# Router logits from rows and weights split into a rounded upper part and a remainder

## The edit

Each router operand becomes a pair of rounded values (`F32R`): an upper part and what is left of it. For the rows, ScalarE's copy now writes the upper part, and VectorE subtracts it from PSUM (`lower_h2T`); for the weights, VectorE does it once ahead of the loop. The upper rows multiply upper and lower weights side by side (72 columns), the lower rows the upper weights alone (36 columns). VectorE adds the two halves of 36 columns before the choices. TensorE now waits for `h2T_lo_done`. The router's weights move to the area of `srow`, so their load also waits for `out_misc`.

```diff
+        h2T_hi = pack("h2T_hi", [KD, P], F32R)
+        wr_parts = pack("wr_parts", [KD, 2, NR], F32R)
...
+        pack = Pack(SROW, SROW + 12 * DA)
+        h2T_lo = pack("h2T_lo", [KD, P], F32R)
+        wr = pack("wr", [KD, NR])
...
             sp.wait_ge(pv_done, LAST_FAR)
+            sp.wait_ge(out_misc, 16 * 4)
...
                     if p >= 1:
-                        pe.wait_ge(h2T_copied, 2 * p)
+                        pe.wait_ge(h2T_lo_done, 2 * p)
                         pe.wait_ge(lg_used, p)
...
-                    pe.wait_ge(h2T_copied, 2 * p + 1)
-                if pair == 2:
-                    if p < NT - 1:
-                        pe.wait_ge(h2T_copied, 2 * p + 2)
-                    else:
-                        pe.wait_ge(h2T_last, 1)
+                if pair % 2 == 0:
+                    pe.wait_ge(h2T_lo_done, 2 * p + pair // 2 + 1)
                 for k in range(2 * pair, 2 * pair + 2):
-                    ins = mm(bank(4)[0:w, 0:NR], h2T[:, k, 0:w], wr[:, k, :],
-                             start=(k == 0), stop=(k == KD - 1))
+                    mm(bank(4)[0:w, 0:2 * NR], h2T_hi[:, k, 0:w], wr_parts[:, k, :, :].rearrange("p a n -> p (a n)"),
+                       start=(k == 0), stop=False, skip_group_check=True)
+                    ins = mm(bank(4)[0:w, 0:NR], h2T_lo[:, k, 0:w], wr_parts[:, k, 0, :],
+                             start=False, stop=(k == KD - 1), skip_group_check=True)
...
-                    nc.scalar.copy(h2T[:, 4 * half:4 * half + 4, 0:w],
+                    nc.scalar.copy(h2T_hi[:, 4 * half:4 * half + 4, 0:w],
...
-                lg = bank(4)[0:w, 0:NR]
+                lg = r_lg[0:w, :]
...
                 dve.wait_ge(lg_ready, p + 1)
+                vec.tensor_reduce(lg, bank(4)[0:w, 0:2 * NR].rearrange("p (a n) -> p n a", a=2), X, ALU.add).then_inc(lg_used, 1)
+                dve.wait_ge(lg_used, p + 1)
...
+            def lower_h2T(p, half):
+
+                w = rows(turn[p])
+                k = slice(4 * half, 4 * half + 4)
+                vec.tensor_tensor(h2T_lo[:, k, 0:w], bank(4 + half)[:, 0:4 * w].rearrange("p (k t) -> p k t", k=4),
+                                  h2T_hi[:, k, 0:w].bitcast(F32), ALU.subtract).then_inc(h2T_lo_done, 1)
...
-            vec.tensor_tensor(wr, wr, gffn_k.unsqueeze(2).broadcast_to([P, KD, NR]), ALU.mult).then_inc(wr_ready, 1)
+            step(vec.tensor_tensor(wr, wr, gffn_k.unsqueeze(2).broadcast_to([P, KD, NR]), ALU.mult))
+            step(vec.tensor_copy(wr_parts[:, :, 0, :], wr))
+            vec.tensor_tensor(wr_parts[:, :, 1, :], wr, wr_parts[:, :, 0, :].bitcast(F32), ALU.subtract
+                              ).then_inc(wr_ready, 1)
...
-                    residual(p, 0)
+                    dve.wait_ge(h2T_copied, 2 * p - 1)
+                    lower_h2T(p - 1, 0)
+                    residual(p, 0, (0,))
+                    dve.wait_ge(h2T_copied, 2 * p)
+                    lower_h2T(p - 1, 1)
+                    residual(p, 0, (1,))
...
+            dve.wait_ge(h2T_copied, 2 * NT - 1)
+            lower_h2T(NT - 1, 0)
             dve.wait_ge(h2T_ready, 2 * NT)
-            vec.tensor_copy(h2T[:, 4:8, :], bank(5).rearrange("p (k t) -> p k t", k=4)).then_inc(h2T_last, 1)
+            step(vec.tensor_copy(h2T_hi[:, 4:8, :], bank(5).rearrange("p (k t) -> p k t", k=4)))
+            lower_h2T(NT - 1, 1)
             recip_ffn(NT - 1)
```

More of the change, by code:

```diff
@@ L207, in program @@
         h2 = [pack(f"h2_{s}", [D]) for s in range(2)]
-        h2T = pack("h2T", [KD, P])
-        rt_end = Pack(pack.next, MISC + 28672)
-        pack = Pack(MISC + 28672, END)
+        h2T_hi = pack("h2T_hi", [KD, P], F32R)
+        wr_parts = pack("wr_parts", [KD, 2, NR], F32R)
         gffn = pack("gffn", [D])
+        rt_end = Pack(pack.next, END)
+        pack = Pack(SROW, SROW + 12 * DA)
+        h2T_lo = pack("h2T_lo", [KD, P], F32R)
+        wr = pack("wr", [KD, NR])
         gffn_k = pack("gffn_k", [KD])
-        wr = pack("wr", [KD, NR])
         rbias = pack("rbias", [NR])
@@ L226, in program @@
         r_top1, r_top2 = (rt(f"r_top{i}", [NE]) for i in (1, 2))
+        r_lg = rt("r_logits", [NR])
         r_e4 = rt("r_is_group", [NGRP])
@@ L385, in program @@
         wr_ready = sem("wr_ready")
-        h2T_last = sem("h2T_last")
+        h2T_lo_done = sem("h2T_lo_done")
         class Flow:
@@ L1873, in choose_first @@
                 dve.wait_ge(lg_ready, p + 1)
+                vec.tensor_reduce(lg, bank(4)[0:w, 0:2 * NR].rearrange("p (a n) -> p n a", a=2), X, ALU.add).then_inc(lg_used, 1)
+                dve.wait_ge(lg_used, p + 1)
                 vec.scalar_tensor_tensor(out=r_g[0:w, t, :], in0=lg[:, 0:NGRP], scalar=scale, in1=rbias[0:w, 0:NGRP],
                                          op0=ALU.mult, op1=ALU.add)
-                vec.scalar_tensor_tensor(out=r_le[0:w, :], in0=lg[:, NGRP:NR], scalar=scale, in1=rbias[0:w, NGRP:NR],
-                                         op0=ALU.mult, op1=ALU.add).then_inc(lg_used, 1)
-                dve.wait_ge(lg_used, p + 1)
+                step(vec.scalar_tensor_tensor(out=r_le[0:w, :], in0=lg[:, NGRP:NR], scalar=scale,
+                                              in1=rbias[0:w, NGRP:NR], op0=ALU.mult, op1=ALU.add))
                 step(vec.tensor_reduce(gm, r_g[0:w, t, :], X, ALU.max))
```

## The computation

```python
tok = jnp.concatenate([_rmsnorm(hp, norm_ffn[layer]).reshape(B * S, D),
                       _rmsnorm(hs, norm_ffn[layer]).reshape(DB * DS, D)], axis=0)
...
lg = jnp.matmul(x, w_rg, preferred_element_type=jnp.float32) + b_rg    
p_group = jax.nn.softmax(lg, axis=-1)
g_sel = jnp.argmax(lg, axis=-1)
le = (jnp.matmul(x, w_re, preferred_element_type=jnp.float32) + b_re)
...
top_v, top_i = lax.top_k(le_sel, TOP_K)
```

## Where the time went without the edit

| | before |
|---|---|
| median of 3 runs | 1166.84 us (1164.52 to 1167.87) |
| profiled execution | 1167.5 us |
| its span in the profile | 1165.7 us |
| TensorE busy (PE) | 1133.7 us, 97% |
| VectorE busy (DVE) | 826.3 us, 71% |
| ScalarE busy (ACT) | 640.2 us, 55% |
| share of the chain that ended last | PE 93%, DVE 3% |
| stage 513 to 528 us of the span: PE, DVE, ACT busy | 15.00, 13.03, 4.85 us |
| granted clock in that stage, as a share of full | 1.00 |

### One profiled run, no edit

The page is one execution under the profiler, slowest core; times in us unless marked ns, Lnnn a source line. Parts: engine busy times, 40 slices in busy tenths (PEclk is TensorE's granted clock), DMA queues, the critical chain, the costliest instruction groups (busy, mean ns, idle before and its releaser), DMA issues.

```text
span 1165.7 us, 17492 instructions
## 1 busy us (share of the span) xinstructions
PE 1133.7 (97%) x7026; PEld 885.9 (76%) x7026; DVE 826.3 (71%) x1172; ACT 640.2 (55%) x796; POOL 103.7 (9%) x130
## 2 busy tenths in 40 slices
PE   7999999999999999999999999999999999999994
PEld 6999999999867668887677777777777777777761
DVE  5314434312387648887898898898898888988976
ACT  7221330211078722334577777777777777777744
POOL 1002110012000000000130100101100111001010
PEclk9999999999999989998999999999999999999998
DMA  8216464333050051114899999999999999999777
GB/s 251 61 47 193 128 238 165 108 109 109 14 171 20 26 220 73 73 73 162 331 405 394 384 398 384 386 396 383 385 389 384 387 392 384 388 388 376 308 264 291
DMA packets 77941, 292.54 MB, mean 251 GB/s; under 512 B 9689, under 2 KB 34393, under 8 KB 52962
## 3 DMA queue, kind: packets, MB, share of 16 engines
q1 hardware_dynamic: 66178, 259.78, 58.8%
q0 software_dynamic: 11680, 31.62, 8.2%
HBM read 270.09 MB, written 33.77 MB: 261 GB/s over the span
## 4 chain that ended last, share of the span: by engine, by line
PE 93%; DVE 3%; DMA 1%; ACT 1%; issue 1%; SPq 0%; POOL 0%; DVEq 0%; POOLq 0%; ACTq 0%
PE psum L1187 10%; PE psum L1185 10%; PE psum L1186 10%; PE psum L854 8%; PE psum L856 8%; PE psum L855 8%; PE psum L1214 5%; PE psum L1216 5%; PE psum L1215 5%; PE psum L989 3%; PE psum L991 3%; PE psum L990 3%; PE psum L1174 2%; PE psum L939 2%; PE psum L955 1%; PE psum L933 1%
## 5 line engine op out<-in xcount | busy, mean ns | idle before, releaser
L854 PE MATMUL psum<-h_hi,w_hi 128*128 128x344 f32 (+2 forms) x576 | 185.8, 323 | 3.1 <-DVE h_lo L1681 3.0
L856 PE MATMUL psum<-h_hi,w_lo 128*128 128x344 f32 (+2 forms) x576 | 184.0, 319 | 0.0
L855 PE MATMUL psum<-h_lo,w_hi 128*128 128x344 f32 (+2 forms) x576 | 183.9, 319 | 0.0
L2112 DVE TENSOR_TENSOR w_down_lo<-w_down,w_down_hi 128x2048 fp32r<-128x2048 f32 x62 | 139.3, 2288 | 44.9 <-ACT w_down_hi L1504 44.9
L2112 DVE TENSOR_TENSOR w_gate_lo<-w_gate,w_gate_hi 128x2048 fp32r<-128x2048 f32 x64 | 143.8, 2288 | 16.3 <-ACT w_gate_hi L1504 15.0
L2112 DVE TENSOR_TENSOR w_up_lo<-w_up,w_up_hi 128x2048 fp32r<-128x2048 f32 x64 | 143.7, 2287 | 2.8
L1504 ACT CAST w_gate_hi<-w_gate 128x2048 fp32r<-128x2048 f32 x64 | 119.3, 1919 | 1.7 <-DMA w_gate<-in_w_gate 1.7
L1504 ACT CAST w_up_hi<-w_up 128x2048 fp32r<-128x2048 f32 x64 | 119.5, 1921 | 1.0 <-DMA w_up<-in_w_up 1.0
L1504 ACT CAST w_down_hi<-w_down 128x2048 fp32r<-128x2048 f32 x62 | 115.1, 1905 | 0.0
L854 PEld LDWEIGHTS psum<-h_hi,w_hi 128*128 128x128 f32 x576 | 108.2, 188 | 5.5 <-DVE h_lo L1681 3.9
L856 PEld LDWEIGHTS psum<-h_hi,w_lo 128*128 128x128 f32 x576 | 108.3, 188 | 0.0
(11 more groups left out here) (287 smaller groups left out, 1926.0 us busy)
## 6 DMA issues: line engine op xcount, KB each, us to landing
w_gate<-in_w_gate SPq DMA_DIRECT2D x64, 1024.0 KB, 16.8
w_up<-in_w_up SPq DMA_DIRECT2D x64, 1024.0 KB, 16.7
w_down<-in_w_down SPq DMA_DIRECT2D x64, 1024.0 KB, 15.5
w_raw<-in_w_in SPq DMA_DIRECT2D x24, 512.0 KB, 4.0
y_tile<-y_rows SPq DMA_DIRECT2D x16, 512.0 KB, 10.6
kv<-in_cache_k POOLq DMA_DIRECT2D x24, 256.0 KB, 4.4
kv<-in_cache_v POOLq DMA_DIRECT2D x24, 256.0 KB, 4.8
x_tile<-in_x_prompt SPq DMA_DIRECT2D x8, 512.0 KB, 5.3
```

Source lines behind the costliest of these rows:

```text
L854: mm(ps, wh[:, k, :], h_hi[:, k, cols], start=(k == 0), stop=False)
L855: mm(ps, wh[:, k, :], h_lo[:, k, cols], start=False, stop=False)
L856: ins = mm(ps, wl[:, k, :], h_hi[:, k, cols], start=False, stop=(k == KD - 1))
L2112: vec.tensor_tensor(dst[:, part, :], src[:, part, :], hi[:, part, :].bitcast(F32), ALU.subtract).then_inc(split, 1)
```

## A guess before measuring

TensorE, running without a gap in the projection stage, was taken as the bound: 1166.8 us before, plus 8 for waits in six tiles and 1.8 after the last projection, gave 1176.6 us, range 1170.5 to 1180.5.

## On the chip

The edit cost 1.3% of the run time.

The changed kernel took 1180.57 us (median of 4 runs, 1178.55 to 1184.65) beside 1165.76 us for the kernel before (4 runs): a ratio of 1.0131, 95% interval 1.0109 to 1.0153. That is 14.8 us slower, and 0.07 us above the range given.

What follows compares the result with a forecast made beforehand.

Steps and rivals of the forecast that it cites:

- the wait: At a tile's first router product: TensorE waits about 1.4 us for VectorE's subtraction, in each of six tiles.
- tail: After the last projection, in the serial chain of the choices: two subtractions and two small sums add about 1.8 us.
- Six waits: Projection stage: TensorE's delay at the first router product returns in six tiles, 8.4 us, less some overlap, say 8.
- The new products: Router products between the projection's matmuls: 0.13 us each, as the old ones; TensorE's own gain put at zero.
- The rival: Router products cost a third: some 0.3 us saved on each of 36 pairs, 10.8 us, ending at 1166 us; faster 0.05.
- starting time: Whole kernel before the change: taken as 1166.8 us, to which the added times were summed.

## Looking back

### Why the prediction was right about the wait and too low in its sum

- **The main cause.** TensorE, without a gap in this stage before, now waits in six tiles for a subtraction on VectorE: 7.8 us of waits, 1.36 us in a full period, all released by that subtraction. The prediction had this, with its place: the first router product of each of the six tiles was forecast to start some 1.4 us late, since the subtraction stands behind 3.1 us of square sums and what follows them in VectorE's order. With the first half's subtraction moved ahead of them, and no work taken away, the kernel took 1172.6 us instead of 1181.2 us.
- **The step that failed: a late start was charged with its own length alone.** The sum of waits and tail held no term for TensorE's clock, and gave no reason for leaving it out. All three profiles of the change have stretches at 1.2 GHz in a stage that was at 2.4 GHz throughout before, each begun behind a wait; in one profile a period took 20.39 us instead of 16.65. With useless products in the six gaps the granted clock stayed at 1.00 and the kernel took 1177.4 and 1177.7 us, beside 1181.2 and 1181.4 us unfilled: the lower clock costs 3.6 to 3.8 us of the some 15. The Trainium skill, "TensorE: Matmul & The Clock Gate", section "HAM oscillation — how this bites in real kernels", tells of a kernel whose TensorE waited 3 to 5 us for a transfer in each round and ran at half clock behind every such wait. The trace agrees in what the lower clock does, matmuls 0.43 us apart instead of 0.23; here, though, waits of 1.3 to 1.4 us were enough, and of 18 waits in three profiles five were followed by it.
- **Six waits were put at 8.4 us, less some overlap, 8: too small.** With the waits filled and the clock steady the stage grew by 9.8 us (115.91 us from the residual at 434.22 to that at 550.13, against 106.07). Some 0.3 us of it lies in the last tile (15.93 us against 15.65), which has no such wait; with the new products and the sum of the logits but no subtractions that tile took 15.92 us, so it isn't the subtraction's. The six cost 9.5 us, 1.6 us each. The rows show why: from the start of the last wide matmul to the first product it is 1.76 us instead of 0.23, 1.53 us late, and the first pair of chunks behind a wait takes 0.47 us (513.21 to 513.68) instead of 0.36. Together 1.64 us. No overlap shows that could be taken off.
- **The new products were forecast to cost what the old ones did: that held, on weak grounds.** The forecast took 0.13 us a record from durations, which hold a modelled end, and compared records of 36 columns with records that the profile shows as 192 wide. By the distance between starts four records, two chunks, take 0.36 us before and after, 0.09 each. With the new products but without the subtractions the kernel took 1164.4 us, ratio 0.9990 (0.9975 to 1.0006). The rival, products that overlap their weight loads and cost a third, gets no support.
- **The tail was put at 1.8 us, and is 1.0 to 1.4.** From the last residual to the list of rows to fetch (`gidx`) it is 13.97 us before and 14.94 to 15.38 in the six profiles with subtractions; without them it is 13.98. The fetch behind it took 5.7 us before and 5.7 to 7.2 in those six, for which no experiment gives a cause.

The sum as measured: 9.5 us of waits, 1.0 to 1.4 us in the tail, 3.6 to 3.8 us at the lower clock, 14.1 to 14.7 us; measured were 14.8. That 1176.6 us came within 4.0 us of 1180.6 is in part luck: the missing clock, and waits put 1.5 us too low, were partly offset by a tail put 0.4 to 0.8 us too high and by a starting time, 1166.8 us, 1.1 us above the 1165.8 us measured beside the change.

### What to carry to other kernels

An operand that a second engine has to finish costs the bottleneck what that engine has in its list ahead of it, even where that engine has idle time later in the same period; so look up where the new instruction stands, and put the part that is waited for first. Price a gap in TensorE's stream by the distance from start to start, not by the idle time alone (1.64 us for 1.36 here), and look at the granted clock of the whole stage, since repeated short gaps took it down here. A gap that can't be closed can be filled: two idle products in each of six gaps were worth 3.6 to 3.8 us here.

### What the runs showed of the hardware that was not expected

Gaps of 1.0 to 1.4 us, one in 16.65 us, were enough for stretches at 1.2 GHz in all three profiles of the change, five in all, two of them some 10 us long, not behind the same waits each time. Gaps of 0.42 to 0.65 us in 15.74 us showed none in the one profile there is. The low stretches don't show as waiting: in the period of 20.39 us TensorE waited 1.35 us, as in its neighbours, and the other 3.7 us are slower matmuls. Behind one low stretch of 10 us the next wait even shrank to 0.37 us; the idle time of TensorE thus shows too little of the loss in just the periods that lost most.
